# Relative-position bias taken relative to its clipped value, zeroing of an invisible quarter after the exponential, and value-projection biases added at evacuation

## The chip, the cores and the metric

The kernel runs on the 8 cores of one Trainium2 chip. Each core computes one sequence of the batch of 8, with no exchange between cores. The metric is the device time in microseconds of the slowest core. Every engine has its own instruction queue, in program order: TensorE (PE), VectorE (DVE), ScalarE (ACT), GpSimd (POOL) and SyncE (SP). DMAs are issued from POOL (those that convert f32 in memory to bf16 on the way) and from SP.

## What is computed

One encoder layer on x (2048 tokens of 1024 features per sequence): a SwiGLU feed-forward block, a token mixer, a second SwiGLU block, each with a norm ahead, a norm behind and a residual. The change lies in the mixer, and there in group B and in the two value projections:

```python
proj = h @ w_in + b_in                         # qa | ka | va | qb | kb | vb
# group B: 8 heads of 64; a query sees its own chunk of 64 tokens and the 8 before
rel_idx = clip(t - s, -128, 128) + 128         # t query, s key
s_B = q.k / 8 + rel_bias_b[head, rel_idx]      # invisible keys: -1e30
p = softmax(s_B)                               # group B has no sink
o_B = p @ v_B
```

For keys more than 127 tokens back the index is 256 for every query and key, so that the bias is one number per head. A softmax doesn't change when one number per head is taken from all its scores. Group A has windows of 3 chunks, a distance bias and a sink per head; only its value bias is touched.

## The kernel before, in words

The sequence is done in two halves of 1024 tokens, 8 tiles of 128 each. Per half: `gu_phase` (gate and up projections of the first block), `down_mix` (down projection, norm and residual of each tile, and the norm and transposes for the mixer), `mixer`, a second `gu_phase` for what the mixer has not yet done of the second block, and `down_final`. In the profiled execution the mixer lies at about 302 to 532 us in half 0 and 925 to 1169 us in half 1, and `down_mix` of half 0 at 216 to 302 us.

**Tables.** `load_tables` (L418, called after the last weight group of the first gate-and-up phase, near 217 us) sends three converting DMAs from POOL: MASK, EB (4 types of 8 heads by 128 by 128, bias of distances 0, -1, -2 and -4 tiles) and EA. `table_op` (L424, L425) runs for types 0 to 3 ahead of the evacuation of tiles 3 to 6 in `down_mix` (L1202) and makes EB = 8 x bias + mask in place, one DVE instruction of 1024 elements per type. The types -2 and -3 share one table; -4 also masks a quarter: keys 0 to 63 of the tile four back are invisible to queries 64 to 127.

**Projections.** `proj_V` (L720) makes the values of group B of one tile: 8 matmuls of 512 columns (L726) and a ninth (L728) of a ones matrix with the bias row, then a copy by ACT (L731) into VB. `proj_VA` (L735) is the same for group A with 128 columns (L741, L743), copied by DVE (L746). Each runs 8 times per half, tiles 0 to 3 ahead of the attention and 4 to 7 within it. `proj_T` (L712) makes queries and keys.

**Attention.** A unit pair `s_pair` (L875) is one key tile against one query tile for 8 heads in two PSUM banks: two matmuls of an identity with the table (L885, 512 columns each, `start=True`), then for group B 8 matmuls of 64 rows by 128 columns (L895; the two halves of the array's rows work side by side), for group A two of 512 columns (L889); then two exponentials by ACT (L901) into two of the 10 buffers PT. `pv_unit` (L912) multiplies each by the values (L923, four matmuls of 65 columns). Group B has key tiles 0 to -4, where they exist: 30 pairs in half 0 and 40 in half 1. Those at -2, -3 and -4 are 6, 5 and 4 in half 0 and 8 each in half 1: 39 in all, 12 of them at -4. When a query tile is done, `finalize` (DVE), then a chain of 13 steps on ACT, DVE, PE (L973, L988, L525) and POOL makes the output projection, norm, residual, and the next block's input.

**Order of the work.** `mixer` holds a planner that runs when the program is built. It keeps an estimated clock per engine (`Sched.model`, with `cost` given per operation) and puts next on PE whichever is ready first of: a chain step, the oldest waiting `pv_unit`, the next `s_pair` (while at most 8 units wait), or a filler: projections of tiles 4 to 7 (`early`, `mid`), then gate-and-up chunks of the second block (`gu_chunk`, L786), allowed only once tile 3 has left its chain. Dependencies become semaphore waits; a wait stops its engine's queue. After the last unit the remaining chunks run (the late part), and the down-projection weights (`wd_piece`) start to load. `save_kv` copies keys and values of tiles 4 to 7 by SP into KAP, KBP, VAP and VBP for half 1; before that VBP is unused.

## Time and profile before

| What | Value |
|---|---|
| Median of 3 runs | 1338.79 us (1337.23 to 1339.17) |
| Profiled execution | 1339.02 us, span of its slowest core 1337.5 us |
| Spans of the 8 cores | 1332.2 to 1337.5 us |
| Mean granted TensorE clock | 0.996 to 0.998 |
| Busy share of the span | PE 95%, ACT 33%, DVE 34%, POOL 14% |
| DMA | 148.25 MB moved, mean 111 GB/s |

The span runs from the first to the last instruction of a core; 1.5 us lie around it. A matmul of 512 columns is shown as 379 ns long, but matmuls overlap; what one costs in a stream is the distance of its start to the next one's.

### The profile page before, as it was taken

The page shows a single profiled execution, that of the slowest core. Times are in us where ns is not written, and L with a number is a line of the kernel's source. Part 1 is how long each engine was busy: PE and PEld are TensorE (multiplying, and loading weights), DVE is VectorE, ACT ScalarE, POOL GpSimd, SP SyncE. Part 2 cuts the span into 40 slices and gives each one's busy share as a digit, 9 for nine tenths or more (in the row PEclk, how much of TensorE's full clock was granted, in tenths as well). Part 3 has the DMA queues.
Part 4 walks back from the last instruction along what each step waited for, and adds up shares of the span by engine and source line. Part 5 has one row for each costly group of instructions (what it writes and reads, how often), then busy time and mean ns, then how long its engine had stood idle before and what let it go on. Part 6 is the DMA issues. An engine that isn't in the chain of part 4 may idle for free.

```text
span 1337.5 us, 21760 instructions; the slowest of 8 cores (1332.2 to 1337.5 us)
## 1 busy us (share of the span) xinstructions
PE 1272.5 (95%) x7941; PEld 606.3 (45%) x7941; DVE 456.9 (34%) x835; ACT 445.2 (33%) x902; POOL 188.0 (14%) x394
## 2 busy tenths in 40 slices
PE   2699999999999999999999999999999999999997
PEld 1344444554454444444444444444445444444443
DVE  2132112453463455212442212244135455512132
ACT  2241111333666552211432111143366654311111
POOL 3011101221121112101320001011011111200000
PEclk9999999999999999999999999999999999999999
DMA  9998977748236339983448674401613234999111
GB/s 176 172 202 152 171 120 122 137 84 150 41 57 134 73 66 167 173 158 131 149 152 167 113 126 85 78 1 34 109 27 66 53 67 93 164 165 160 32 48 63
DMA packets 32096, 148.25 MB, mean 111 GB/s; under 512 B 3274, under 2 KB 8567, under 8 KB 20344
## 3 DMA queue, kind: packets, MB, share of 16 engines
q0 software_dynamic: 26128, 129.64, 54.6%
q1 hardware_dynamic: 5864, 17.22, 3.8%
q8 instruction: 66, 1.08, 0.3%
q14 instruction: 38, 0.31, 0.1%
HBM read 258.36 MB, written 8.40 MB: 199 GB/s over the span
## 4 chain that ended last, share of the span: by engine, by line
PE 91%; DMA 4%; ACT 1%; issue 1%; DVE 1%; POOL 0%; DVEq 0%; ACTq 0%; another core or an unknown queue 0%; POOLq 0%
PE psall L677 21%; PE psall L636 17%; PE psall L639 17%; PE psall L786 10%; PE psall L712 6%; PE psall L988 4%; PE psall L885 3%; DMA RING<-w_gu 3%; PE psall L726 2%; PE psall L923 2%; PE psall L895 2%; PE psall L667 1%; DMA R<-w_ada 1%; PE psall L525 1%; PE psall L437 1%
## 5 line engine op out<-in xcount | busy, mean ns | idle before, releaser
L677 PE MATMUL psall<-R 128*128 128x512 bf16 x1320 | 288.6, 379 | 0.0
L636 PE MATMUL psall<-HT,RING 128*128 128x512 bf16 x928 | 220.9, 381 | 7.2 <-DMA RING<-w_gu 5.3
L646 DVE TENSOR_TENSOR R<-SG,psall 128x512 bf16<-128x512 f32 x136 | 93.5, 687 | 383.2 <-ACT SG L644 356.9
L639 PE MATMUL psall<-HT,RING 128*128 128x512 bf16 x928 | 219.9, 380 | 0.0
L644 ACT ACTIVATE SG<-psall 128x512 f32<-128x512 f32 x136 | 81.2, 597 | 376.6 <-PE psall L639 376.5
L677 PEld LDWEIGHTS psall<-R 128*128 128x128 bf16 x1320 | 128.3, 98 | 151.3
L786 PE MATMUL psall<-HT,RING 128*128 128x512 bf16 x640 | 146.9, 379 | 1.0 <-ACT HT L509 0.9
L636 PEld LDWEIGHTS psall<-HT,RING 128*128 128x128 bf16 x928 | 90.5, 98 | 116.5 <-issue 9.8
L639 PEld LDWEIGHTS psall<-HT,RING 128*128 128x128 bf16 x928 | 91.1, 98 | 110.3 <-issue 1.4
L901 ACT ACTIVATE R<-psall 128x512 bf16<-128x512 f32 x202 | 107.1, 599 | 44.1 <-PE psall L895 30.6
L561 ACT ACTIVATE SG<-psall 128x1024 bf16<-128x1024 f32 x32 | 32.8, 1024 | 188.6 <-PE psall L677 188.6
L712 PE MATMUL psall<-HT,RING 128*128 128x512 bf16 x416 | 94.7, 379 | 0.0
L786 PEld LDWEIGHTS psall<-HT,RING 128*128 128x128 bf16 x640 | 59.0, 98 | 68.7 <-issue 2.4
L484 POOL TENSOR_SCALAR ST<-ST 128x1 f32<-128x1 f32 (+1 forms) x108 | 25.1, 232 | 428.2 <-ACT SG L561 184.3
L569 DVE TENSOR_TENSOR XH<-psall,GG 128x1024 f32<-128x1024 f32 x32 | 39.1, 1222 | 133.3 <-ACT SG L561 133.3
L509 ACT ACTIVATE HT<-psall,COLA,GMOD 128x128 bf16<-128x128 bf16 (+1 forms) x180 | 68.7, 464 | 24.4 <-DVE COLA L442 15.7
L486 POOL TENSOR_TENSOR ST<-ST,NHALF 128x1 f32<-128x1 f32 (+1 forms) x108 | 70.4, 652 | 16.4 <-POOL ST L484 0.6
L285 POOL DMA_DIRECT2D RING<-w_gu x53 | 30.2, 573 | 283.1 <-PE psall L639 231.3
L593 DVE SCALAR_TENSOR_TENSOR X<-XH,ST,X 128x1024 f32<-128x1024 f32 x48 | 61.7, 1284 | 10.3 <-DVE XH L569 4.9
L988 PE MATMUL psall<-R,HT 128*128 128x512 bf16 x256 | 60.5, 379 | 0.0
L495 ACT ACTIVATE SG<-X 128x1024 bf16<-128x1024 f32 x40 | 42.2, 1056 | 51.4 <-DVE X L593 50.1
L712 PEld LDWEIGHTS psall<-HT,RING 128*128 128x128 bf16 x416 | 38.6, 98 | 45.1 <-issue 1.9
(131 smaller groups left out, 1051.5 us busy)
## 6 DMA issues: line engine op xcount, KB each, us to landing
RING<-w_gu POOLq DMA_DIRECT2D x53, 1024.0 KB, 9.9
R<-w_down POOLq DMA_DIRECT2D x44, 512.0 KB, 16.8
R<-w_ada POOLq DMA_DIRECT2D x10, 1024.0 KB, 20.5
RING<-w_in POOLq DMA_DIRECT2D x10, 1024.0 KB, 9.9
RING<-w_ada POOLq DMA_DIRECT2D x8, 1024.0 KB, 10.0
out<-X SPq DMA_DIRECT2D x16, 512.0 KB, 2.6
R<-w_gu POOLq DMA_DIRECT2D x5, 1024.0 KB, 54.9
X<-x POOLq DMA_DIRECT2D x8, 512.0 KB, 27.6
```

The lines of the kernel that those rows point to most:

```text
L486: S.op('pool', lambda e: e.tensor_tensor(out=ST[:, c3:c3 + n], in0=ST[:, c3:c3 + n], in1=NHALF[:, 0:n], op=ALU.pow), reads=k1 + [("nhalf", ...
L509: S.op('act', lambda e: e.activation(out=dst, in_=psrc, func=AF.Identity, bias=sh, scale=GMOD[:, s, k:k + 1]), reads=rd, writes=wkeys, cos ...
L593: S.op('dve', lambda e: e.scalar_tensor_tensor(out=X[:, t, :], in0=XH[:, xb, :], scalar=ST[:, c3:c3 + 1], in1=X[:, t, :], op0=ALU.mult, op ...
L636: e.matmul(PS[bG][:], lhsT=rb[:, k, jj * 128:(jj + 1) * 128], rhs=HT[:, k, tb * 512:(tb + 1) * 512], start=(k == 0), stop=(k == 7))
L639: ins = e.matmul(PS[bU][:], lhsT=rb[:, k, 256 + jj * 128:256 + (jj + 1) * 128], rhs=HT[:, k, tb * 512:(tb + 1) * 512], start=(k == 0), sto ...
L644: S.op('act', (lambda e, bG=bG, sgi=sgi: e.activation(out=SG[:, sgi, :], in_=PS[bG][:], func=AF.Silu)), reads=[ps_key(bG)], writes=[("sg", ...
L646: S.op('dve', (lambda e, bU=bU, sgi=sgi, j=j, tb=tb: e.tensor_tensor(out=AT[:, tb, j, :], in0=SG[:, sgi, :], in1=PS[bU][:], op=ALU.mult)), ...
L677: ins = e.matmul(PS[bk][:], lhsT=AT[:, t // 4, j, (t % 4) * 128:(t % 4 + 1) * 128], rhs=WD[:, j, hh * 512:(hh + 1) * 512], start=(j == 0), ...
L712: ins = e.matmul(PS[bank][:], lhsT=RING[:, slot, k, g * 128:(g + 1) * 128], rhs=HT[:, k, tb * 512:(tb + 1) * 512], start=(k == 0), stop=(k ...
L786: ins = e.matmul(PS[bank][:], lhsT=RING[:, slot, k, part * 256 + jj * 128:part * 256 + (jj + 1) * 128], rhs=HT[:, k, 0:512], start=(k == 0 ...
L901: S.op('act', (lambda e, r=r, pi=pi: e.activation(out=PT[pi], in_=PS[sb_[r]][:], func=AF.Exp, scale=0.125)), reads=[banks[r]], writes=[("p ...
L988: e.matmul(PS[bank][:], lhsT=HT[:, k, m * 128:(m + 1) * 128], rhs=WOUT[:, hh, k, :], start=(k == 0), stop=False)
```

## The change

It leaves the -2, -3 and -4 pairs without a table, takes from every bias of group B the head's value at index 256, clears the invisible quarter in PT with DVE after the exponentials, and adds the two value biases with DVE as it evacuates. The tables have 2 types, loaded as f32 into the space of VBP by SP; one DVE instruction subtracts the head's value and a second makes the bf16 table. The table operations go from tiles 3 to 6 to tiles 2 and 4, two instructions each. The arrays and DMA sources shrink to match.

```diff
     def load_tables():
         for i, (dst, src, key) in enumerate(((MASK[:], maskB_d, ("mask",)),
-                                             (EB[:].rearrange("p a h q -> p (a h q)"), rbT_d, ("eb",)),
                                              (EA[:].rearrange("p a h q -> p (a h q)"), biasA_d, ("ea",)))):
             S.op('pool', (lambda e, dst=dst, src=src: e.dma_start(out=dst, in_=src)), writes=[key], dma=("tab", i))
+        dma_sp(RB0[:], rb0_d.partition_broadcast(128), [("rb0",)], ch=("c", 20))
+        dma_sp(EBF, rbT_d[0], [("ebf",)], ch=("c", 21))
+        dma_sp(BV[:], brow_d[0, 0:640].partition_broadcast(128), [("bv",)], ch=("c", 23))
 
     def table_op(ty):
+        S.op('dve', lambda e: e.tensor_tensor(out=EBV, in0=EBV, in1=RB0[:].unsqueeze(2).broadcast_to([128, 8, 128]),
+                                              op=ALU.subtract), reads=[("rb0",), ("ebf",)], writes=[("ebf",)])
         S.op('dve', lambda e: e.scalar_tensor_tensor(
-            out=EB[:, ty, :, :], in0=EB[:, ty, :, :], scalar=8.0,
+            out=EB[:, ty, :, :], in0=EBV, scalar=8.0,
...
+        if ty == 0:
+            dma_sp(EBF, rbT_d[1], [("ebf",)], ch=("c", 22))
...
             def fn(e):
                 for k in range(8):
...
-                             start=(k == 0), stop=False)
-                return e.matmul(PS[bank][:], lhsT=ONES[:, :], rhs=BHL[:, 0:512], start=False, stop=True)
...
-            S.op('act', lambda e: e.copy(out=VB[:, t, :].rearrange("p (h e) -> p h e", e=65)[:, :, 0:64],
-                                         in_=PS[bank][:].rearrange("p (h d) -> p h d", d=64)),
-                 reads=[ps_key(bank)], writes=[("VB", t)], regions=("R2",))
+            S.op('dve', lambda e: e.tensor_tensor(out=VB[:, t, :].rearrange("p (h e) -> p h e", e=65)[:, :, 0:64],
+                                                  in0=PS[bank][:].rearrange("p (h d) -> p h d", d=64),
+                                                  in1=BV[:, 0:512].rearrange("p (h d) -> p h d", d=64), op=ALU.add),
+                 reads=[ps_key(bank), ("bv",)], writes=[("VB", t)], regions=("R2",))
...
-        tyB = {0: 0, -1: 1, -2: 2, -3: 2, -4: 3}
+        tyB = {0: 0, -1: 1}
...
-                for r in range(2):
+                plain = kind == "B" and ko not in tyB
+                for r in range(0 if plain else 2):
...
-                                           rhs=QBT[rows, j, tl], start=False, stop=(j == 3))
+                                           rhs=QBT[rows, j, tl], start=plain and j == 0, stop=(j == 3))
...
-            S.op('pe', fn, reads=rd + [("ea",), ("eb",), ("identb",)], writes=banks, regions=("R2",), cost=0.85)
+            S.op('pe', fn, reads=rd + [("ea",), ("eb",), ("identb",)], writes=banks, regions=("R2",), cost=0.36 if kind == "B" and ko not in tyB else 0.85)
...
+            if kind == "B" and ko == -4:
+                for r in range(2):
+                    pi = (u + r) % NPT
+                    S.op('dve', (lambda e, pi=pi: e.memset(PT[pi].rearrange("p (h q) -> p h q", q=128)[0:64, :, 64:128], 0.0)),
+                         writes=[("pt", pi)], regions=(PTR[pi],), cost=0.2)
...
-            if 3 <= t < 7:
-                table_op(t - 3)
+            if t in (2, 4):
+                table_op(t // 2 - 1)
```

`proj_VA` changes as `proj_V` does (no bias matmul; DVE's copy of 128 columns becomes an add of BV). The planner's costs of the two projections go from 1.95 to 1.73 and from 0.54 to 0.5. The copy into VBP by `save_kv` also waits for the table work in that space.

## Rows read from the trace of the kernel before

**Rows 1.** The page: busy time, share and instructions; the chain by engine.

```profile
PE 1272.5 (95%) x7941; PEld 606.3 (45%) x7941; DVE 456.9 (34%) x835; ACT 445.2 (33%) x902; POOL 188.0 (14%) x394
...
PE 91%; DMA 4%; ACT 1%; issue 1%; DVE 1%; POOL 0%; DVEq 0%; ACTq 0%; another core or an unknown queue 0%; POOLq 0%
```

**Rows 2.** Waits of PE over the span: total us, times, longest.

```profile
PE psall L437 <- DMA R<-w_ada: 10.1, 3, 5.1
...
PE psall L525 <- ACT R L901: 1.6, 1, 1.6
...
PE psall L923 <- DVE ST L940: 0.6, 1, 0.6
```

**Rows 3.** Busy time by stretch: length, PE, PEld, DVE, ACT, POOL, PEclk, DMA share.

```profile
1046.50:1061.50 15.00, 12.86 (x168) 6.61 (x167) 7.64 (x19) 12.90 (x30) 2.69 (x7) 1.00 0.38 72
338.00:498.50 160.50, 158.83 (x1324) 77.85 (x1325) 82.34 (x178) 96.33 (x207) 25.80 (x59) 1.00 0.38 72
961.00:1129.00 168.00, 164.78 (x1481) 81.22 (x1480) 78.44 (x166) 105.95 (x226) 24.72 (x57) 1.00 0.29 55
...
498.50:532.00 33.50, 32.00 (x166) 14.89 (x164) 19.73 (x34) 11.43 (x26) 8.52 (x18) 1.00 0.94 154
```

**Rows 4.** Groups by line and form: count, busy us, mean ns, idle before.

```profile
L885 PE MATMUL psall<-EB,IDENTB 128*128 128x512 bf16 x140 | 41.8, 380 | 0.0
...
L728 PE MATMUL psall<-BHL,ONES 128*128 128x512 bf16 x16 | 6.1, 379 | 0.0
...
L743 PE MATMUL psall<-BHL,ONES 128*128 128x128 bf16 x16 | 3.5, 219 | 0.0
```

**Rows 5.** PE in order of time, pairs of half 1: start, length, what.

```profile
1048.94 0.40 PE L895 MATMUL psall<-R 64*128 64x128 bf16 x8
...
1049.27 0.60 PE L885 MATMUL psall<-EB,IDENTB 128*128 128x512 bf16 x2
...
1049.80 0.40 PE L895 MATMUL psall<-R 64*128 64x128 bf16 x8
```

**Rows 6.** PE in order of time, value projection of half 0.

```profile
309.76 1.89 PE L726 MATMUL psall<-RING,HT 128*128 128x512 bf16 x8
...
311.49 0.38 PE L728 MATMUL psall<-BHL,ONES 128*128 128x512 bf16 x1
...
311.71 1.89 PE L726 MATMUL psall<-RING,HT 128*128 128x512 bf16 x8
```

**Rows 7.** Groups by line and form, on DVE and ACT.

```profile
L901 ACT ACTIVATE R<-psall 128x512 bf16<-128x512 f32 x202 | 107.1, 599 | 44.1 <-PE psall L895 30.6 <-PE psall L889 13.5
...
L593 DVE SCALAR_TENSOR_TENSOR X<-XH,ST,X 128x1024 f32<-128x1024 f32 x48 | 61.7, 1284 | 10.3 <-DVE XH L569 4.9 <-DVE XH L581 2.3 <-POOL ST L486 2.3
...
L581 DVE TENSOR_TENSOR XH<-psall,GG 128x512 f32<-128x512 f32 x32 | 22.0, 688 | 39.1 <-ACT SG L575 37.7 <-PE psall L895 1.2
...
L731 ACT CAST R<-psall 128x512 bf16<-128x512 f32 x16 | 9.4, 588 | 22.1 <-PE psall L728 22.1
...
L942 DVE TENSOR_TENSOR XH<-psall,ST 128x128 f32<-128x128 f32 x16 | 4.7, 292 | 1.7
...
L746 DVE CAST R<-psall 128x128 bf16<-128x128 f32 x16 | 3.8, 286 | 1.9 <-PE psall L743 1.9
...
L407 DVE MEMSET BHL<- 128x1664 bf16 x1 | 1.4, 1445 | 0.3 <-issue 0.3
...
L404 DVE MEMSET ONES<- 128x128 bf16 x1 | 0.2, 165 | 0.0
```

**Rows 8.** In order of time, one tile of `down_mix` with its table operation.

```profile
259.84 1.23 DVE L425 SCALAR_TENSOR_TENSOR EB<-EB,MASK 128x1024 bf16<-128x1024 bf16 x1
...
266.10 0.75 DVE L502 TENSOR_SCALAR XH<-X,ST 128x1024 bf16<-128x1024 f32 x1 [2.45 <-POOL ST L486]
...
270.15 0.61 PE L525 MATMUL psall<-IDENTB,XH 128*128 128x128 bf16 x8
```

**Rows 9.** In order of time, within the first stretch of rows 3.

```profile
1058.18 0.61 PE L525 MATMUL psall<-IDENTB,XH 128*128 128x128 bf16 x8 [1.55 <-ACT R L901]
```

**Rows 10.** Busy time by 10 us, columns as in rows 3: DMA share and GB/s last.

```profile
510.00:520.00 10.00, 10.00 (x48) 4.51 (x46) 4.59 (x7) 3.18 (x7) 1.59 (x4) 1.00 1.04 171
...
560.00:570.00 10.00, 10.00 (x48) 4.49 (x47) 2.06 (x3) 1.76 (x3) 0.53 (x1) 1.00 1.03 173
```

More of the change, by code:

```diff
@@ L156, in _const_tables @@
             biasA[:, ko, h, :] = np.where(valid, b, NEGM).astype(np.float32)
-    maskB = np.zeros((128, 4, 128), dtype=np.float32)
-    for ty, koff in enumerate((0, -1, -2, -4)):
+    maskB = np.zeros((128, 2, 128), dtype=np.float32)
+    for ty, koff in enumerate((0, -1)):
         dchunk = qc - (2 * koff + sc)
@@ L725, in fn @@
                 for k in range(8):
-                    e.matmul(PS[bank][:], lhsT=HT[:, k, t * 128:(t + 1) * 128], rhs=RING[:, slot, k, 0:512],
-                             start=(k == 0), stop=False)
-                return e.matmul(PS[bank][:], lhsT=ONES[:, :], rhs=BHL[:, 0:512], start=False, stop=True)
-            S.op('pe', fn, reads=ring_keys(idx) + [("HT", t, k) for k in range(8)] + [("ones",), ("bhi",), ("blo",)],
-                 writes=[ps_key(bank)], cost=1.95)
-            S.op('act', lambda e: e.copy(out=VB[:, t, :].rearrange("p (h e) -> p h e", e=65)[:, :, 0:64],
-                                         in_=PS[bank][:].rearrange("p (h d) -> p h d", d=64)),
-                 reads=[ps_key(bank)], writes=[("VB", t)], regions=("R2",))
+                    ins = e.matmul(PS[bank][:], lhsT=HT[:, k, t * 128:(t + 1) * 128], rhs=RING[:, slot, k, 0:512],
+                                   start=(k == 0), stop=(k == 7))
+                return ins
+            S.op('pe', fn, reads=ring_keys(idx) + [("HT", t, k) for k in range(8)], writes=[ps_key(bank)], cost=1.73)
+            S.op('dve', lambda e: e.tensor_tensor(out=VB[:, t, :].rearrange("p (h e) -> p h e", e=65)[:, :, 0:64],
+                                                  in0=PS[bank][:].rearrange("p (h d) -> p h d", d=64),
+                                                  in1=BV[:, 0:512].rearrange("p (h d) -> p h d", d=64), op=ALU.add),
+                 reads=[ps_key(bank), ("bv",)], writes=[("VB", t)], regions=("R2",))
         def proj_VA(tag, t, bank):
@@ L740, in fn @@
                 for k in range(8):
-                    e.matmul(PS[bank][:, 0:128], lhsT=HT[:, k, t * 128:(t + 1) * 128],
-                             rhs=RING[:, slot, k, 128:256], start=(k == 0), stop=False)
-                return e.matmul(PS[bank][:, 0:128], lhsT=ONES[:, :], rhs=BHL[:, 512:640], start=False, stop=True)
-            S.op('pe', fn, reads=ring_keys(idx) + [("HT", t, k) for k in range(8)] + [("ones",), ("bhi",), ("blo",)],
-                 writes=[ps_key(bank)], cost=0.54)
-            S.op('dve', lambda e: e.tensor_copy(out=VA[:, t, :].rearrange("p (h e) -> p h e", e=65)[:, :, 0:64],
-                                                in_=PS[bank][:, 0:128].rearrange("p (h d) -> p h d", d=64)),
-                 reads=[ps_key(bank)], writes=[("VA", t)], regions=("R2",), cost=0.25)
+                    ins = e.matmul(PS[bank][:, 0:128], lhsT=HT[:, k, t * 128:(t + 1) * 128],
+                                   rhs=RING[:, slot, k, 128:256], start=(k == 0), stop=(k == 7))
+                return ins
+            S.op('pe', fn, reads=ring_keys(idx) + [("HT", t, k) for k in range(8)], writes=[ps_key(bank)], cost=0.5)
+            S.op('dve', lambda e: e.tensor_tensor(out=VA[:, t, :].rearrange("p (h e) -> p h e", e=65)[:, :, 0:64],
+                                                  in0=PS[bank][:, 0:128].rearrange("p (h d) -> p h d", d=64),
+                                                  in1=BV[:, 512:640].rearrange("p (h d) -> p h d", d=64), op=ALU.add),
+                 reads=[ps_key(bank), ("bv",)], writes=[("VA", t)], regions=("R2",), cost=0.25)
         S.op('pool', lambda e: e.memset(VA.rearrange("p t (h e) -> p t h e", e=65)[:, :, :, 64:65], 1.0),
@@ L1169, in save_kv @@
                 (VBP[:], VB[:, 4:8, :], [("VB", t) for t in range(4, 8)] + [("vbones",)]))):
-            dma_sp(dst, src, [("kvp", i)], reads=keys, ch=("kv", i), regions=("R2",))
+            dma_sp(dst, src, [("kvp", i)] + ([("ebf",)] if i == 3 else []), reads=keys, ch=("kv", i), regions=("R2",))
     wd_late = {7: [8], 8: [9], 9: [10]}
```

26 lines of the change are left out of this document (16 added, 10 removed).

## The prediction, made before the changed kernel ran

> **What bounds the kernel now.** I read the page first. TensorE is busy 95% of the span and makes up 91% of the chain that ended last [rows 1]. So work taken from TensorE counts nearly in full, unless something else becomes late where it is taken away. I then read the waits of TensorE: the large ones lie outside the mixer, such as the 10.1 us for the adaLN weights early on; inside it the longest is 1.6 us, once, for an exponential, and waits of a `pv_unit` for VectorE come to 0.6 us [rows 2]. The stretches say the same. In the attention part of half 0 TensorE is busy 158.83 of 160.5 us, in half 1 164.78 of 168.0; ScalarE has 96.33 and 105.95 us there, VectorE 82.34 and 78.44 [rows 3]. The granted clock is 1.00 in all of them, the 2.4 GHz level. The reader is to see that the mixer is bound by TensorE with ScalarE at 60 to 63%, second and not close on average.
>
> On average isn't everywhere. Between 1046.5 and 1061.5 us half 1 has no filler: the projections are used up and tile 3 has not left its chain. There TensorE is busy 12.86 and ScalarE 12.90 of 15 us [rows 3], and the 1.55 us wait falls in it [rows 9]. That is the place where less work on TensorE may buy nothing.
>
> **The tables that go.** The 140 table matmuls of group B [rows 4] belong to 70 pairs, and 39 of these (15 in half 0, 24 in half 1) lose their two. What is one worth? The mean of 380 ns counts overlap. In a stream the ninth matmul of `proj_V` starts at 311.49 and the next one at 311.71 us, 0.22 us, and the eight before it take 1.73 us, 0.216 each [rows 6]. Two are worth 0.43. The pair shows 0.53 us from the first table matmul (1049.27) to the first L895 (1049.80) [rows 5], so 0.10 us is added on the way from matmuls of 128 rows to matmuls of 64 rows. After the change the L895 of a plain pair mostly follows an L923 or an L786, which use 128 rows, so I take the 0.10 us as staying: 39 x 0.43 = 16.8 us. If it went with the tables, it would be 39 x 0.53 = 20.7 us. Where two plain pairs follow one another, the way back is saved as well: 8 matmuls of L895 take 0.33 us to the next start [rows 5]. The planner decides how often, and I add nothing for it.
>
> The Trainium skill (TensorEngine Tiling, Key Properties) states that changing the tiling mode drains TensorE, while changing only the tile doesn't. The extra 0.10 us agrees with that. By this rule the drain hangs on the change of mode and stays as long as the neighbours use all rows, which gives the sum I use; without the rule the 20.7 us would stand.
>
> **The value biases.** 16 matmuls of 512 columns [rows 4] at 0.22 are 3.5 us [rows 6]. Those of 128 columns are a quarter: 16 x 0.055 = 0.9 us, an estimate by columns. Their evacuations: for group B ScalarE loses 16 x 0.588 us and VectorE gains 16 x 0.688 (a PSUM operand and an f32 row operand, like L581). For group A VectorE's 286 ns become about 292, like L942 [rows 7]. I cost this at nothing. Cover: in the first part four banks are in turn and a tile takes 1.73 us of TensorE against 0.69 of VectorE; in the attention VectorE is busy about half. If that cover were gone, a late bank would show as a wait of L726 or L712 for VectorE, up to 1 us each for a handful of tiles. ScalarE, the second limit, is relieved of 9.4 us.
>
> **The table work.** VectorE had four operations of 1.23 us, now it has four of the same 1024 elements; f32 input should leave them near 1.2, since L593 with two f32 inputs takes 1.284 [rows 7]. They come two at a time, at tiles 2 and 4. One such tile shows the slack: with one operation the scaled tile is ready at 266.85 (266.10 + 0.75), and TensorE's transposes that need it begin at 270.15 [rows 8]. A second operation takes 1.3 of the 3.3 us. I cost this at nothing; late next would be those transposes. Queues: POOL's loses the 2 MB (f32) read for EB and half of the mask, ahead of adaLN weights that are not late. SP's gains four DMAs. Three wait for nothing and go at about 217 us, over 20 us ahead of use. The fourth waits for VectorE at tile 2; behind it on SP stand only the gate rows and the copies of `save_kv`, which are due later, and its data is due two tiles (21 us) on. I cost the queues at nothing.
>
> **The clears.** 24 memsets of 64 partitions x 256 elements. Between the rows of 128 (165 ns) and 1664 elements (1445 ns) [rows 7] an element is 0.83 ns, so one is 0.27 us, 6.5 us of VectorE in all, beside TensorE. What they add is a wait. The memset stands in VectorE's queue at the place of the pair, and halts it until the exponential is done: behind it may wait gates (L581), residual adds, `finalize` and the chunks' products (L794). And the `pv_unit` now waits for VectorE, not ScalarE. From both sides: 0 if other work is ready, as up to 8 units may be pending; at most about 1.28 + 2 x 0.27 = 1.8 us per pair, if it sits behind a residual add with nothing to fill. A gain isn't excluded by order alone but has no cause here. I take 0.2 us for each of the 12 pairs, 2.4 us, near the lower end, because today's waits of L923 for VectorE are 0.6 us in the whole kernel [rows 2] and the planner knows of the dependency.
>
> **ScalarE's pace.** A pair needs 2 x 0.599 = 1.20 us of ScalarE [rows 7]. A plain pair now takes TensorE 0.86 - 0.43 = 0.43 us, plus its products. In the stretch without filler there are 7 pairs of group B, about 4 of them plain; their 4 x 0.43 = 1.7 us are lost. Fillers will also be used up somewhat earlier in both halves. I take 2.5 us in all; bounds 0 and half of the 16.8, 8.4 us.
>
> **DMA behind it.** From 500 to about 575 us the DMA engines are full (shares 1.04 and 1.03) with down and gate-up weights, though TensorE doesn't wait [rows 10]. The work between the issue of these loads and their use is not what is shortened: it lies behind the last unit. I cost this at nothing, provided as many chunks stay late; the planner caps the chunks within the attention in both kernels.
>
> **Sum.** Removed 16.8 + 3.5 + 0.9 = 21.2; given back 2.4 + 2.5 = 4.9; net 16.3 us. The profiled execution took 1339.0 us (span 1337.5, and 1.5 around it), within 0.3 us of the median. 1339.0 - 16.3 = 1322.7 us.
>
> **The rivals.** (a) All of it is kept, or the drain goes too: the fillers cover everything. 1339.0 - 21.2 = 1317.8, and with the drain (39 x 0.10 = 3.9 more) 1313.9. For it: TensorE hardly waits now, and ScalarE is relieved. Against it: the stretch of rows 9. Chance 0.17. (b) ScalarE sets the pace of runs of plain pairs and half of the table gain is lost: 21.2 - 8.4 - 2.4 = 10.4, so 1328.6 us. For it: 12.90 against 12.86 us in that stretch; against it: 60 to 63% over the whole attention [rows 3]. Chance 0.17. (c) Slower: the clears halt VectorE. In each of the 12 pairs at -4 the chain of VectorE steps behind the memset (gate, residual add, scaling), on which the transposes and the release of the fillers hang, would slip. Price per pair P; it decides from P = (21.2 - 2.5) / 12 = 1.6 us, against the upper bound of 1.8. At 1.8: 1339.0 - 21.2 + 2.5 + 21.6 = 1341.9 us. For it: a queue in order; against it: 8 pending units and VectorE half idle. Chance 0.02. (d) The change doesn't shorten TensorE's stream, because the planner's new order opens as many gaps as it closes: 1339 us. Against it: under 5 us idle in each attention part now. Chance 0.04. The forecast itself has 0.60.
>
> **How the numbers follow.** The forecast's own range by its bounds is 1319 to 1326. The range 1316 to 1330 takes in (a) down to some share of the drain and (b) with a little more; it leaves out the rest of (a), (c) and (d) and tails. A measurement of this kernel can tell 0.2%, 2.7 us. Faster by more: forecast, (a) and (b), 0.94. Within: 0.03, most of (d). Slower: 0.03, (c) and the rest of (d).
>
> **What would show it.** In the changed profile: L885 from EB x62 instead of x140, no L728 and L743; TensorE's busy time down by some 21 us; the attention parts shorter by about 6 to 7 us (half 0) and 9 to 10 (half 1), `down_mix` unchanged; 0.43 us from an L923 or L786 start to the L923 behind a plain pair's L895s. Waits of L923 for a memset summing to about 2.4 us, and waits for L901 to about 4. Wrong would be: L923 waiting for the memset by over 1 us a pair; waits of L636 or L786 for weights near 505 to 575 us; a wait of L525 in tiles 3 or 5 of `down_mix`; or a wait of L712 for a value evacuation.

## The result: 2.4 us faster, where 16 were forecast

| | Before | After |
|---|---|---|
| Median, 20 runs each | 1338.78 us | 1336.36 us (1334.47 to 1339.10) |
| Ratio, 95% interval | | 0.9984 [0.9978, 0.999] |
| Profiled execution | 1339.02 us, span 1337.5 | 1337.04 us, span 1335.5 |
| TensorE busy, slowest core | 1272.5 us | 1252.2 us |

The forecast was 1322.7 us with a range of 1316 to 1330; the measured time lies above it, and within the 0.2% that count as no change. In some executions the cores of a die run at a lower granted clock and take longer: every ratio in this document leaves these out, while the medians given beside the ratios are of all executions. The page of the changed kernel, busy time and chain by engine, answers to [rows 1]:

```profile
PE 1252.2 (94%) x7831; PEld 601.1 (45%) x7831; DVE 471.2 (35%) x875; ACT 436.0 (33%) x886; POOL 193.2 (14%) x393
...
PE 83%; DMA 9%; DVE 2%; issue 2%; ACT 2%; POOL 1%; DVEq 0%; ACTq 0%; POOLq 0%
```

TensorE does 20.3 us less (1272.5 to 1252.2) on the slowest core of each kernel, yet the span falls by 2.0. In the 1252.2 are matmuls at the low clock; core 3 goes from 1269.2 to 1247.1, 22.1 us less, where 21.2 were forecast. The share of DMA in the chain has gone from 4% to 9%. So the work was removed, and waits took its place, on the slowest core above all waits for DMAs. The next view, span and mean granted clock of each core, says that half of the cores lose far more than the others:

```profile
core 0: 1321.1 us, clock 0.998
core 1: 1329.9 us, clock 0.996
core 2: 1333.7 us, clock 0.992
core 3: 1319.2 us, clock 0.998
core 4: 1323.2 us, clock 0.996
core 5: 1332.0 us, clock 0.996
core 6: 1335.5 us, clock 0.992
core 7: 1321.0 us, clock 0.997
```

Core 3 spans 1319.2 us, 13.0 less than the fastest core of before (1332.2), and core 6 spans 1335.5. In every pair 0-1, 2-3, 4-5, 6-7 one core is fast and one slow. It isn't chance: in the 20 executions 78 of the 80 pairs lie more than 7 us apart (median 11.6), the faster cores of the pairs averaging 1322.1 us and the slower 1333.4. Of the kernel before, in 19 executions beside the first experiments, 2 of 76 pairs do (median 3.9; 1333.5 and 1337.5). The metric takes the slowest of eight, so it sees almost nothing of the gain.

Where does a slow core lose it? The table cuts each span at the start of the first or last matmul of a stage, as the trace has them in order of time. "Late" runs from the last `pv_unit` of a half to the second `gu_phase`.

| us | before, core 0 | after, core 3 (fast) | after, core 6 (slow) |
|---|---|---|---|
| to `down_mix` of half 0 | 216.4 | 212.1 | 215.0 |
| `down_mix`, half 0 / 1 | 87.4 / 79.1 | 87.4 / 79.1 | 87.4 / 79.1 |
| projections | 34.4 / 35.3 | 33.3 / 34.4 | 35.5 / 34.4 |
| attention | 155.7 / 168.3 | 150.8 / 158.8 | 150.8 / 158.8 |
| late | 38.2 / 40.0 | 39.4 / 41.3 | 46.1 / 45.7 |
| second `gu_phase` | 82.9 / 82.9 | 82.9 / 82.9 | 82.9 / 82.9 |

Attention takes 4.9 and 9.5 us less on all eight cores, the projections 1.1 and 0.9 less on core 3: 16.4 us, beside the forecast's net of 16.3. The late parts, whose instructions the change doesn't touch, give back 2.5 us on core 3 and 13.6 on core 6 (7.9 and 5.7).

That 16.4 meets 16.3 is in part luck, because work has also changed place. The gate-and-up matmuls of half 0, in the attention and in the late part (columns: length, PE busy (count), PEld busy (count), PEclk, DMA share, GB/s), before on core 0:

```profile
338.16:493.84 155.68, 41.74 (x176) 15.52 (x176) 1.00 0.39 74
493.84:532.08 38.24, 31.90 (x144) 13.91 (x144) 1.00 0.83 135
```

and after on core 3:

```profile
332.79:483.62 150.83, 39.87 (x168) 14.77 (x168) 1.00 0.38 70
483.62:523.00 39.38, 33.79 (x152) 14.59 (x152) 1.00 0.88 158
```

One chunk, 8 matmuls or 1.7 us, has left the attention of half 0 for the late part: 19 chunks are late there instead of 18. In half 1 it is 19 in both kernels. The waits of TensorE on core 6 (total us, times, longest) name what it waits for there:

```profile
PE psall L798 <- DMA RING<-w_gu: 8.9, 2, 4.5
...
PE psall L798 <- DVE SG L806: 2.2, 2, 1.1
PE psall L724 <- DMA RING<-w_in: 1.9, 2, 1.0
...
PE psall L941 <- DVE R L919: 1.3, 3, 0.5
```

L798 is the gate-and-up chunk (L786 of before). The same first line for cores 0 to 5 and 7 has 4.4, 6.9, 7.3, 2.2, 2.1, 7.6 and 3.7 us. L724 is `proj_T`: it waits for a load of `w_in` in the projections of half 0, on core 6 and also on cores 1 and 5 (1.3 and 1.8 us), where the kernel before waits 0.3 us on one core. In [rows 2] there is no wait of L786 for `w_gu`, but they are those of core 0. Three other cores of the same execution have one in half 1, of 0.4, 0.9 and 1.4 us (cores 2, 7 and 4); core 4:

```profile
PE psall L786 <- DMA RING<-w_gu: 1.4, 1, 1.4
```

So this load was at its limit before the change. Core 6 in order of time, half 0, whose last `pv_unit` is at 488.7 us (start, length, engine, what; the wait ahead in brackets):

```profile
497.25 0.57 POOL L498 TENSOR_TENSOR ST<-ST,NHALF 128x1 f32<-128x1 f32 x1
...
498.93 0.72 POOL L498 TENSOR_TENSOR ST<-ST,NHALF 128x2 f32<-128x2 f32 x1
...
499.60 0.92 POOL L288 DMA_DIRECT2D RING<-w_gu  x1
500.52 1.32 POOL L619 DMA_DIRECT2D R<-w_down  x2
501.83 0.55 POOL L288 DMA_DIRECT2D RING<-w_gu  x1
502.35 1.61 POOL L619 DMA_DIRECT2D R<-w_down  x3
...
524.00 8.13 PE L798 MATMUL psall<-HT,RING 128*128 128x512 bf16 x24 [4.43 <-DMA RING<-w_gu]
```

and the same block on the fast core 3:

```profile
496.75 0.55 POOL L288 DMA_DIRECT2D RING<-w_gu  x1
...
514.96 5.34 PE L798 MATMUL psall<-HT,RING 128*128 128x512 bf16 x24 [0.46 <-DMA RING<-w_gu]
```

Two things are to be seen. The second ring load is issued at 501.83 us and needed at 519.57 (524.00 - 4.43). Ahead of it stand the ring load of 499.60 and the two pieces of 500.52; with its own bytes that is 1.05 + 1.05 + 1.05 = 3.15 MB (a ring load is 1.05 MB as written, a piece half of that). By the rates of the windows below, 125 GB/s until 510 us and 168 after, they take 8.2 + 12.6 = 20.8 us, an estimate. The block that needs it starts 22.2 us after its issue. And 24 matmuls take 8.13 us instead of 5.34: after the wait the granted clock has fallen. The windows of core 6, columns as in [rows 3], show both:

```profile
500.00:510.00 10.00, 10.00 (x60) 5.05 (x59) 7.82 (x15) 3.19 (x7) 3.96 (x7) 1.00 0.76 125
510.00:520.00 10.00, 9.57 (x45) 4.12 (x43) 4.85 (x8) 3.39 (x7) 1.59 (x4) 1.00 1.04 168
520.00:530.00 10.00, 6.00 (x15) 2.21 (x16) 1.79 (x3) 0.82 (x3) 1.38 (x3) 0.66 1.02 170
```

and those of core 7, the other core of its pair, where the block waits 1.36 us:

```profile
500.00:510.00 10.00, 10.00 (x48) 4.57 (x47) 4.89 (x8) 1.80 (x5) 0.00 (x0) 1.00 1.04 198
510.00:520.00 10.00, 8.64 (x41) 3.75 (x39) 5.64 (x8) 3.24 (x7) 2.96 (x7) 1.00 1.02 166
```

PEclk 0.66 in 520 to 530 us is a mix of the 2.4 and the 1.2 GHz level; TensorE had run at 1.00 until it waited. Of the 6.7 us between core 6 and core 3 in this late part, 4.0 are the longer wait (4.43 - 0.46) and 2.8 the slower matmuls (8.13 - 5.34). In half 1 core 6 waits 4.50 us, and 24 matmuls take 7.03 us. The Trainium skill (TensorE: Matmul & The Clock Gate, on how the oscillation bites in real kernels) describes such a fall of the clock driven by DMA waits; the rows agree, the number here being the 2.8 us.

Why is the load late now, when it was early enough before? By the trace of both kernels, in us after the last `pv_unit`:

| | ring loads issued | pieces issued | second load needed | from issue to need |
|---|---|---|---|---|
| before, half 0 | 4.7, 11.5 | 5.4, 9.2, 12.1, 12.6, 13.1 | 30.2 | 18.7 |
| before, half 1 | 9.3, 13.3 | 1.4, 9.9, 10.4, 13.8, 14.3 | 32.0 | 18.7 |
| after, half 0 | 10.9, 13.1 | 0.7, 11.8, 12.6, 13.7, 14.2, 14.7 | 30.9 | 17.7 |
| after, half 1 | 11.2, 13.4 | 0.8, 12.1, 12.9, 13.9, 14.4, 15.0 | 30.9 | 17.5 |

The units of the last tile take TensorE less time, so the chain steps of tiles 6 and 7 (residual, square, root) fall further behind the last unit. On POOL their roots (L498 in the rows of core 6) stand ahead of the first ring load. So the bytes ahead of the second are issued within 2.2 us of it instead of 4.0 (half 1) or 6.8 (half 0), and five pieces go out with the two loads within 3 us, where half 1 of before has four within 5, while the time from issue to need is 1.0 and 1.2 us shorter. From issue to landing the second load took 16.6 and 18.6 us on core 0 of the kernel before, 17.8 and 18.9 on core 3 of the change, 21.8 and 21.6 on core 6. That is the theory which the experiments had to test.

### The profile page after: what moved, and what is told of

Its sections match the earlier page's. It is cut to its first block, busy times and chain, and to the rows that moved or that the text cites. A ratio compares the mean times of both kernels' runs of the same rounds, so it can differ in the third digit from the quotient of the medians.

```text
span 1335.5 us, 21613 instructions; the slowest of 8 cores (1319.2 to 1335.5 us)
## 1 busy us (share of the span) xinstructions
PE 1252.2 (94%) x7831; PEld 601.1 (45%) x7831; DVE 471.2 (35%) x875; ACT 436.0 (33%) x886; POOL 193.2 (14%) x393
## 4 chain that ended last, share of the span: by engine, by line
PE 83%; DMA 9%; DVE 2%; issue 2%; ACT 2%; POOL 1%; DVEq 0%; ACTq 0%; POOLq 0%
PE psall L689 21%; PE psall L648 17%; PE psall L651 17%; PE psall L798 7%; DMA RING<-w_gu 6%; PE psall L724 6%; PE psall L1006 3%; PE psall L898 2%; PE psall L941 2%; PE psall L738 2%; DMA R<-w_ada 1%; PE psall L679 1%; PE psall L537 1%; PE psall L908 1%; DMA RING<-w_in 1%
## 5 line engine op out<-in xcount | busy, mean ns | idle before, releaser
L648 PE MATMUL psall<-HT,RING 128*128 128x512 bf16 x928 | 220.6, 381 | 7.1 <-DMA RING<-w_gu 5.4
L689 PEld LDWEIGHTS psall<-R 128*128 128x128 bf16 x1320 | 128.3, 98 | 151.3
L798 PE MATMUL psall<-HT,RING 128*128 128x512 bf16 x640 | 151.7, 388 | 11.6 <-DMA RING<-w_gu 8.9
L648 PEld LDWEIGHTS psall<-HT,RING 128*128 128x128 bf16 x928 | 90.5, 98 | 116.5 <-issue 9.8
L724 PE MATMUL psall<-HT,RING 128*128 128x512 bf16 x416 | 94.8, 379 | 3.9 <-DMA RING<-w_in 1.9
L798 PEld LDWEIGHTS psall<-HT,RING 128*128 128x128 bf16 x640 | 60.0, 100 | 83.6 <-issue 20.5
L573 ACT ACTIVATE SG<-psall 128x1024 bf16<-128x1024 f32 x32 | 32.8, 1024 | 186.7 <-PE psall L689 186.7
L498 POOL TENSOR_TENSOR ST<-ST,NHALF 128x1 f32<-128x1 f32 (+1 forms) x108 | 73.9, 684 | 16.4 <-POOL ST L496 0.8
L724 PEld LDWEIGHTS psall<-HT,RING 128*128 128x128 bf16 x416 | 38.7, 98 | 49.1 <-issue 6.0
## 6 DMA issues: line engine op xcount, KB each, us to landing
R<-w_ada POOLq DMA_DIRECT2D x10, 1024.0 KB, 20.8
```

The costliest lines, as they stand in the source:

```text
L498: S.op('pool', lambda e: e.tensor_tensor(out=ST[:, c3:c3 + n], in0=ST[:, c3:c3 + n], in1=NHALF[:, 0:n], op=ALU.pow), reads=k1 + [("nhalf", ...
L648: e.matmul(PS[bG][:], lhsT=rb[:, k, jj * 128:(jj + 1) * 128], rhs=HT[:, k, tb * 512:(tb + 1) * 512], start=(k == 0), stop=(k == 7))
L689: ins = e.matmul(PS[bk][:], lhsT=AT[:, t // 4, j, (t % 4) * 128:(t % 4 + 1) * 128], rhs=WD[:, j, hh * 512:(hh + 1) * 512], start=(j == 0), ...
L724: ins = e.matmul(PS[bank][:], lhsT=RING[:, slot, k, g * 128:(g + 1) * 128], rhs=HT[:, k, tb * 512:(tb + 1) * 512], start=(k == 0), stop=(k ...
L798: ins = e.matmul(PS[bank][:], lhsT=RING[:, slot, k, part * 256 + jj * 128:part * 256 + (jj + 1) * 128], rhs=HT[:, k, 0:512], start=(k == 0 ...
```

## The experiments

The rivals to it: the clears, or the value part, cost the gain; or the late part suffers from something else in the changed code, to which the weight loads are only a witness. All ratios are to the kernel before on the same chip, with 95% intervals.

**The pieces later.** `w_down` is loaded by `wd_piece`, one per two late chunks. Here all of them start four chunks later, once in the changed kernel and once in that of before.

```diff
-                if wdq[0] % 2 == 0 and wdq[0] <= 16:
-                    wd_piece(1, wdq[0] // 2 - 1)
+                w = wdq[0] - 4
+                if w > 0 and w % 2 == 0 and w <= 16:
+                    wd_piece(1, w // 2 - 1)
...
-        for q in range(wdq[0] // 2, 8):
+        for q in range(max(wdq[0] - 4, 0) // 2, 8):
```

> The changed kernel; in the late part of each mixer the down-projection pieces (w_down) begin four chunks later, so that the two gate-and-up loads have the DMA engines to themselves. Theory 1 (late weights): the change does save some 15 us, as the free cores of the changed kernel show (spans 1319 to 1323 us), and the slowest core loses 7 to 14 us of it because L798 waits for a w_gu load and TensorE then runs at the lower clock for some us. Then the wait is gone, all eight cores lie within 6 us, and the time is 1322 us (1320 to 1325). Theory 2 (the spread of the cores is something else, such as a clock that falls whatever the waits are): 1336 us and the cores still 12 us or more apart. Theory 3 (clears and VectorE take the gain): 1333 us or more on every core.

> The same edit on the kernel before, as the control. Theory 1: nothing waited for weights there, so the time stays within 2 us of 1339. If the later pieces were worth something by themselves, it would fall by 5 us or more, and the first run would have to be read against that.

Changed kernel: 1334.78 us, 0.9955 [0.9944, 0.9967], where 1322 was expected. Before: 1339.83 us, 0.9993 [0.9982, 1.0003]. The first gained 3.9 us (0.0029 x 1339) over the change, far from the whole loss. TensorE's waits on its slowest core (core 7) tell why:

```profile
PE psall L648 <- DMA RING<-w_gu: 8.8, 3, 4.1
PE psall L798 <- DMA RING<-w_gu: 0.5, 1, 0.5
```

The late parts have lost most of their waits (38.8 to 40.7 us in half 0, 39.4 to 41.5 in half 1), and the second `gu_phase` (L648) has gone from 82.9 to between 83.5 and 87.6. The wait moved with the bytes. One early wait of L648, in the first feed-forward block, is in the kernel before too (4.0 to 5.6 us on its cores) and belongs to none of this.

**Each part alone.** Tables only keeps the tables, the clears and the planner's cost for plain pairs, with the value projections of before. Value biases only puts the new `proj_V` and `proj_VA` into the kernel before; BV is bf16 there, loaded by a converting DMA from POOL, and BHL is cut to its last 1024 columns to make room.

The edit of tables only against the changed kernel, for `proj_V` (value biases only has it the other way round):

```diff
-        dma_sp(BV[:], brow_d[0, 0:640].partition_broadcast(128), [("bv",)], ch=("c", 23))
...
+                return e.matmul(PS[bank][:], lhsT=ONES[:, :], rhs=BHL[:, 0:512], start=False, stop=True)
...
-            S.op('dve', lambda e: e.tensor_tensor(out=VB[:, t, :].rearrange("p (h e) -> p h e", e=65)[:, :, 0:64],
-                                                  in0=PS[bank][:].rearrange("p (h d) -> p h d", d=64),
-                                                  in1=BV[:, 0:512].rearrange("p (h d) -> p h d", d=64), op=ALU.add),
+            S.op('act', lambda e: e.copy(out=VB[:, t, :].rearrange("p (h e) -> p h e", e=65)[:, :, 0:64],
+                                         in_=PS[bank][:].rearrange("p (h d) -> p h d", d=64)),
```

> The changed kernel with the value biases done by matmul and their evacuations as before: the tables, the shorter B pairs and the clears alone. The planner's order behind the last unit is then the one of half 1 of the kernel before, with tile 6's transposes ahead of the first late load. Theory 1: no wait for w_gu of over 1 us, the gain is 16.8 less some 4: 1326 us (1323 to 1329), cores within 7 us. If any shortening of the attention brings the wait, whatever the order: 1332 us or more and cores 12 us apart.

> The kernel before with the value biases added by VectorE at evacuation and no bias matmul in the value projections; tables as before. (For room the bias rows are bf16 and the row for the output bias is kept without the value part.) It takes 4.4 us from TensorE. Its order behind the last unit is that of the changed kernel in half 0 (tile 7's root ahead of the first late load, tile 6's transposes later) and that of the kernel before in half 1. Theory 1: a wait for w_gu in half 0 alone, of 1 to 4 us on some cores, with the lower clock behind it: free cores 4 us faster, the slowest as before, 1335 to 1339 us. If the order is not the cause: 1334.5 us with all cores alike.

Tables only: 1328.07 us, 0.9905 [0.988, 0.9929]. Value biases only: 1344.38 us, 1.0031 [1.002, 1.0042], slower than before although 4.4 us of matmuls are gone. Late parts of tables only: 39.0 us in half 0 on four cores (40.6 to 44.6 on the others), 38.9 in half 1 on six. Of value biases only: 40.8 to 46.6 and 38.9 to 42.7. Slowest cores of both, waits of TensorE, first tables only (core 1), then value biases only (core 6):

```profile
PE psall L797 <- DMA RING<-w_gu: 2.8, 2, 1.6
```

```profile
PE psall L789 <- DMA RING<-w_gu: 7.1, 2, 5.1
```

Tables only came near its 1326 us, but not without waits: its slower cores wait up to 2.8 us for the load. Value biases only missed its 1335 to 1339. So the value part shows the same late load without any table touched. It isn't the tables as such that make the load late, but how the order of work around it falls out; and taking 4.4 us from TensorE can cost 0.3%. The traces show the order. In half 0 of value biases only the two ring loads go out 11.0 and 13.2 us after the last unit, as in the change, with 17.7 us to the need, and core 1 waits 5.6 us. In its half 1, and in both halves of tables only, they go out at 9.3 and 13.3, as in half 1 of before, with 18.7 us, and on half of the cores or more the wait is nil or under 1 us. Attention in tables only takes 149.6 and 157.0 us on every core, 3.0 less in sum than in the full change, though TensorE has 8 bias matmuls of either kind more to do in it.

**No clears.** The condition of the memsets is made false. This kernel leaves out the clearing of the invisible quarter.

```diff
-            if kind == "B" and ko == -4:
+            if False:
```

> The changed kernel without the clears, so that keys 0 to 63 of the tile four back are seen by queries 64 to 127 (this part of the computation is left out). The prediction priced them at 2.4 us. If that holds, the attention parts are 150.0 and 157.2 us instead of 150.8 and 158.8 and the late parts keep their waits, so the time is 1 to 3 us below the changed kernel. If the clears halt VectorE as the slower rival had it: 10 us or more come back, all in the attention parts.

1336.28 us, 0.9976 [0.9958, 0.9994], not to be told from the change. Attention takes 151.3 (153.0 on three cores) and 157.6 us: 0.5 more and 1.2 less, where 0.8 and 1.6 less were expected. The rival of the clears falls.

**The pieces sooner, in the kernel before.** If the queue ahead of the ring load sets the late part, crowding it must cost the kernel before, where nothing else is changed: one piece with each of the first eight late chunks.

```diff
-                if wdq[0] % 2 == 0 and wdq[0] <= 16:
-                    wd_piece(1, wdq[0] // 2 - 1)
+                if wdq[0] <= 8:
+                    wd_piece(1, wdq[0] - 1)
...
-        for q in range(wdq[0] // 2, 8):
+        for q in range(min(wdq[0], 8), 8):
```

> The kernel before, with one w_down piece behind each of the first eight late chunks instead of behind every second one. Nothing else changes, TensorE's work and order are those of before. Theory 1: this alone makes the wait: L786 waits 2 to 8 us for w_gu in both late parts (38.2 and 40.0 us become 42 to 48), the lower clock follows on the cores with the longer waits, and the time is 1347 to 1356 us. If DMA order didn't matter: 1341 us.

1362.09 us in two executions, 1.0161 [1.0139, 1.0183]: slower by 21.6 us, more than expected. Attention is as before; the late parts take 45.8 to 48.7 and 51.0 to 54.5 us. Waits of TensorE on core 4:

```profile
PE psall L786 <- DMA RING<-w_gu: 19.2, 2, 11.1
```

The low clock covers 17 to 24 us of a core behind these waits, which the expectation had undercounted. The time from issue to need is that of before (18.8 us), and the load takes 24 to 31. Nothing of the changed code is needed for such a loss: the queue alone makes it, in the old code.

**All the weights later.** To follow the wait that e1 had only moved, the three groups of down weights loaded within `gu_phase` were moved back too, in the changed kernel and in tables only.

```diff
-    wd_late = {7: [8], 8: [9], 9: [10]}
+    wd_late = {11: [8], 13: [9], 15: [10]}
```

(with the four chunks' delay of e1 in both)

> The changed kernel with the late pieces of w_down four chunks later, as in e1, and the last three pieces (8, 9, 10) moved behind the groups 11, 13 and 15 of the gate-and-up phase, where e1 showed new waits for w_gu (gu0 84 to 88 us instead of 82.9). Theory 1 (the DMA queue is full from the last unit on, and TensorE waits for whichever load stands behind a piece): late parts of about 39 us and gate-and-up phases of 82.9 us on all cores, no time at the lower clock in them, and 1323 to 1327 us on a chip where the kernel before takes 1340.9 (ratio 0.987 to 0.990). If the loads are late because of the other cores' traffic and not of the order: the waits stay on the same three or four cores and the ratio stays near 0.9955.

> The same two moves of w_down on the kernel with the table part of the change alone (e3). Free cores of e3 show attention parts of 149.6 and 157.0 us, shorter than the changed kernel's 150.8 and 158.8 although TensorE has 4.4 us more to do, and projection parts 0.9 us longer. Theory 1: late parts near 38.5 us and no waits; ratio 0.985 to 0.988, the same as e8 or 1 to 3 us better. Rival: the value biases on VectorE are worth their 4.4 us, and e8 is 2 us or more better than this.

1338.35 us, 0.9977 [0.9966, 0.9988], and 1332.19 us, 0.9933 [0.9911, 0.9954]: both far from the 0.985 to 0.990 expected, no better than the change and than tables only (whether the second is worse the intervals can't tell). The second `gu_phase` takes 84.3 to 91.2 and 83.8 to 91.1 us. Windows of e8's slowest core, DMA share and GB/s last:

```profile
500.00:510.00 10.00, 10.00 (x60) 5.05 (x59) 7.44 (x14) 3.80 (x10) 4.95 (x9) 1.00 0.53 92
560.00:570.00 10.00, 10.00 (x48) 4.58 (x47) 2.06 (x3) 1.79 (x3) 0.00 (x0) 1.00 0.35 74
580.00:590.00 10.00, 10.00 (x48) 4.51 (x47) 2.06 (x3) 1.79 (x3) 0.53 (x1) 1.00 1.01 162
600.00:610.00 10.00, 10.00 (x48) 4.53 (x47) 1.79 (x3) 1.79 (x3) 1.27 (x2) 1.00 1.04 174
```

The share was 0.53 and 0.35 where the slowest core of the change has 0.76 and 1.02, and the bytes came back later as a full queue. Delay doesn't remove bytes.

**Fewer bytes.** That left the direct test: take bytes away instead of moving them. Of each down weight of the second block only 256 of 1024 columns are loaded, in both kernels, so that their outputs lack the rest of this product; every instruction stays in its place.

```diff
-        S.op('pool', lambda e: e.dma_start(out=WD[:, 2 * g:2 * g + 2, :], in_=wd_d[f][g]),
+        S.op('pool', lambda e: e.dma_start(out=WD[:, 2 * g:2 * g + 2, 0:(256 if f == 1 else 1024)],
+                                            in_=wd_d[f][g][:, :, 0:(256 if f == 1 else 1024)]),
```

> The changed kernel, but each w_down piece of the second block loads only the first 256 of its 1024 columns (the rest of that weight is left out, the matmuls run as before). Every instruction and its order are those of the changed kernel; only the traffic from the last unit on is less. Theory 1 (with its refinement that the two cores of a pair 0-1, 2-3, 4-5, 6-7 take bandwidth from each other, since in 78 of 80 pairs of the 20 runs their spans differ by over 7 us): late parts of 38.8 and 39.4 us on all cores as in the free cores of e1, gate-and-up phases of 82.9, no time at the lower clock behind the beginning, cores within 7 us, 1322 to 1326 us. If the slow cores of the pairs are slow for another reason: 1336 us.

> The same reduced pieces in the kernel before, as the control (the same part of the weight is left out). Theory 1: no load was late there but for 0 to 1.6 us on some cores in the second late part, so 0 to 2 us faster than the kernel before. The ratio of e12 to this one is then what the change is worth without the contention: 0.988, that is 16 us.

Changed kernel: 1324.60 us, 0.9888 [0.9864, 0.9911]. Before: 1338.29 us, 0.9989 [0.9978, 1.0]. The same cut is worth 12.9 us to the changed kernel (0.9984 to 0.9888) and at most 1.5 to that of before, whose interval reaches 1.0. Without the crowd the change is worth 13.5 us (0.9989 - 0.9888, of 1339). Pairs of cores lie 2.5 to 5.8 us apart again, no low clock is left between the first 216 us and the last 9, and the late parts take 38.8 (39.6 on one core) and 39.4 (39.9) us. The spans of the slowest and the fastest core:

```profile
core 1: 1322.9 us, clock 0.996
...
core 4: 1316.7 us, clock 0.998
```

and core 1's windows where core 6 of the change had 168 and 170 GB/s:

```profile
510.00:520.00 10.00, 10.00 (x48) 4.55 (x47) 4.86 (x7) 2.46 (x6) 1.74 (x4) 1.00 1.10 178
520.00:530.00 10.00, 9.46 (x51) 4.39 (x49) 5.62 (x12) 3.74 (x8) 1.53 (x3) 1.00 0.36 76
```

Here the second load of the changed kernel goes out no earlier and is needed as soon (17.1 to 17.5 us behind its issue, on the six cores with complete records), but it lands after 14.2 to 17.8 us. This is the experiment that settles it: most of what the change lacks of its 16 us is the bytes of the down weights around the ring load. Some 2.8 us of the forecast's 16.3 stay missing between these two kernels; the wait for `w_in` is still there (1.1 us on core 1), and the rest is not located. Why the place of the load in the queue moved is read from the traces, and the run after this one bears on it.

**The old costs in the planner.** The order is made by estimates; does it depend on the new ones? The changed kernel with the costs of before:

```diff
-            S.op('pe', fn, reads=rd + [("ea",), ("eb",), ("identb",)], writes=banks, regions=("R2",), cost=0.36 if kind == "B" and ko not in tyB else 0.85)
+            S.op('pe', fn, reads=rd + [("ea",), ("eb",), ("identb",)], writes=banks, regions=("R2",), cost=0.85)
```

(and 1.95 and 0.54 for the two value projections)

> The changed kernel with the planner's costs of before (0.85 us for every pair, 1.95 and 0.54 for the value projections), so that only the planned order differs. In half 0 the first late load then goes out ahead of tile 7's root, in half 1 the order behind the last unit is that of the changed kernel. Theory 1: half 0's late part loses its wait or most of it (39 to 41 us instead of 39.4 to 46.1), half 1's keeps it (41 to 46), and the attention parts stay within 1.5 us of 150.8 and 158.8: 1330 to 1336 us.

1332.83 us, 0.9947 [0.9927, 0.9966]: the same work in another order, 5.0 us better than the change by the ratios. The late part of half 0 takes 37.1 us on all eight cores, so the wait is gone there; in half 1 it stays (41.1 to 46.7). Waits of TensorE on core 3:

```profile
PE psall L798 <- DMA RING<-w_gu: 4.9, 1, 4.9
```

Attention pays for it with 1.2 and 1.8 us. In half 0 the planner has gone back to the order of before: 22 chunks within the attention and 18 late, the ring loads at 4.2 and 11.6 us, 18.7 us to the need. In half 1 it has kept that of the change (17.7 us), and there the wait stays. So with the changed work in it, each half follows its order. An order by luck, then: worse estimates gave a better place to one load.

**A better version.** Tables only with the pieces two chunks later:

```diff
+                w = wdq[0] - 2
```

(else as in e1)

> The table part alone (e3), with the w_down pieces two chunks later and nothing else moved: between e3, whose slower core of each pair waits in the late parts (40 to 44.6 us), and e9, where the waits went into the gate-and-up phase. The DMA engines are full here, so a move only changes which load is late. Theory 1: about the same as e3, 1325 to 1330 us, ratio 0.988 to 0.992; below 0.988 if the order alone was at fault.

1327.54 us, 0.9912 [0.9897, 0.9926]. That is the same as tables only at 0.9905; both beat before by 0.9% and the change by some 10 us. Pairs of cores still lie up to 10.3 us apart, so some of the late load remains.

## Why the prediction was wrong

**The tables and biases (removed 21.2).** Right in size: TensorE is busy 22.1 us less on core 3. In tables only the attention has 18.6 us less of it, 1.7 of them moved with the chunk, so that 16.9 are the tables, forecast at 16.8. The 0.10 us on the way to matmuls of 64 rows did stay: the first L908 of a plain pair starts 0.13 us after the last L941, and L941 matmuls start 0.03 us apart. Groups by form answer to [rows 4] and [rows 7]:

```profile
L898 PE MATMUL psall<-EB,IDENTB 128*128 128x512 bf16 x62 | 18.5, 379 | 0.0
L742 DVE TENSOR_TENSOR R<-psall,BV 128x512 bf16<-128x512 f32 x16 | 11.1, 692 | 16.0 <-PE psall L738 16.0
L919 DVE MEMSET R<- 64x256 bf16 x24 | 6.5, 272 | 8.5 <-ACT R L914 8.5
L757 DVE TENSOR_TENSOR R<-psall,BV 128x128 bf16<-128x128 f32 x16 | 3.5, 281 | 0.0
L435 DVE SCALAR_TENSOR_TENSOR EB<-VBP,MASK 128x1024 bf16<-128x1024 f32 x2 | 2.5, 1226 | 0.2
L433 DVE TENSOR_TENSOR VBP<-VBP,RB 128x1024 f32<-128x1024 f32 x2 | 2.5, 1225 | 0.3 <-issue 0.3
```

62 are left of 140; the memset takes 0.272 us (0.27 forecast), the evacuations 0.692 (0.688) and 0.281 (0.292), the table operations 1.23 (near 1.2). `down_mix` is unchanged at 87.4 us, as costed.

**The clears and ScalarE's pace (given back 2.4 and 2.5).** Too small, and for other reasons. TensorE in the attention parts (columns as in [rows 3]), before on core 0 and after on core 3:

```profile
338.16:493.84 155.68, 154.17 (x1301) 75.64 (x1302) 78.30 (x167) 94.70 (x204) 25.10 (x57) 1.00 0.39 74
960.83:1129.12 168.29, 165.07 (x1485) 81.44 (x1486) 78.44 (x166) 106.07 (x226) 24.72 (x57) 1.00 0.29 55
```

```profile
332.79:483.62 150.83, 144.59 (x1255) 72.85 (x1256) 80.81 (x177) 91.86 (x199) 25.36 (x57) 1.00 0.38 70
950.88:1109.67 158.79, 153.13 (x1429) 78.78 (x1430) 82.67 (x185) 103.19 (x221) 25.24 (x56) 1.00 0.32 58
```

Busy time falls by 21.5 us, the chunk of 1.7 included, and idle time (length less PE busy) rises from 4.7 to 11.9: 7.2 us given back, where 4.9 were forecast for the whole kernel. This is also why half 0 became only 4.9 us shorter and not 6 to 7. That the whole comes out at 16.4 all the same is luck: the moved chunk hides in the attention's part of it. Core 0 of the kernel with fewer bytes, where the load isn't late, has 16.4 us less in projections, attention and late parts together, because other waits in its late parts shrank by as much as the chunk added. Waits for memsets (L941 for L919) are 1.3 us in all, not 2.4, and without the clears the idle time is 11.7. Neither part of the change makes it alone: the idle time is 5.9 us in tables only, with the same clears and the same ScalarE, and 4.7 in value biases only. So it comes with both together and the order the planner then makes: on core 3 nine waits sum to 7.2 us in half 0 where the kernel before has 2.5, the longest of them for a copy of `proj_T` ahead of `proj_V` (L738 for L713, 1.3 us). How much is the evacuation moving to VectorE and how much the order, no run separates.

**DMA behind it (cost nothing).** This is the step that failed. It read: "The work between the issue of these loads and their use is not what is shortened: it lies behind the last unit". The bytes are indeed unchanged. But the issue isn't fixed to the last unit: it is fixed to POOL's queue, in which the roots of tiles 6 and 7 stand ahead, and to the place of the pieces beside it. 1.0 and 1.2 us less from issue to need (18.7 to 17.7 and 17.5), with the bytes ahead of it issued closer to it, opened a wait in each late part. The late parts grew by 13.6 us on the slow core: the two waits are 8.9, the slow matmuls behind them 2.8 and 1.7, the chunk more is 1.7, and 1.5 are other waits that went. The step's proviso, "provided as many chunks stay late", did not hold either: 19 instead of 18 in half 0. And that TensorE doesn't wait for these loads was read on one core, whose load of half 1 landed 18.6 us after its issue with 18.7 allowed; three others waited already. Full DMA engines and no slack mean that any shift of issue against need is a wait. The step also lacked the price of the wait's follower, the low clock, 2.8 us for one wait. The `w_in` load of the projections, late on three cores by 1.3 to 1.9 us, was not looked at.

**The rivals.** (a) and (b) are about the size of the gain in attention. (a) had no waits there, and 7.2 us were given back; (b) lost half of the table gain to ScalarE, and in tables only none of it is missing beyond 1.2 us of idle time. (c) fell with the no-clears run. (d), the planner's order opening as many gaps as it closes, comes nearest in its number (1339 us) and had 0.04; the order did open gaps, but those in the attention take back a third of what was removed there (7.2 of 21.5 us), and the rest of the loss is in the late parts, most of it on half of the cores. The list of what would show it wrong had the right place: waits of L786 for weights near 505 to 575 us. No rival was priced from it, and the range, built of the others, didn't reach. How the narrower range of 1319 to 1326 follows from the bounds 0 and 8.4 us the prediction doesn't show.

**Eight cores as one.** The sum was made on one core's profile. The loss is on one core of each pair, and the metric is the maximum: the mean of the eight spans is 1327.0 us in the profiled execution, 7.8 below before's 1334.8, while the largest, which counts, is 2.0 below before's.

## What to carry to other kernels

Where a queue of loads is full and nothing waits for it, measure for each load, on every core, the time from issue to need against the time it takes; a change that shortens the compute ahead of it can turn that slack into a wait as large as the gain, and the clock that falls behind the wait adds to it. Ask of every DMA in an in-order queue what stands ahead of it there, and whether that moves. When the metric is the slowest of several cores, look at all their spans first; and try the parts of a change one by one, since here tables only gives 0.9905 and both parts together 0.9984.

## What the runs showed of the hardware

**The later core of a pair gets its loads later.** Cores 7 and 6 in the same 5 us of the program, 16 to 21 us after the last unit, columns as in [rows 3]:

```profile
499.93:504.93 5.00, 5.00 (x25) 2.26 (x24) 3.91 (x8) 0.90 (x2) 0.00 (x0) 1.00 1.00 205
504.70:509.70 5.00, 5.00 (x25) 2.26 (x24) 3.91 (x8) 0.90 (x2) 0.00 (x0) 1.00 1.01 162
```

Both have full DMA engines, and core 7 moves 205 GB/s, core 6 162. In each pair of the change and in both halves the second ring load takes longer on the later core (20.3 to 21.8 us against 17.8 to 19.7). In the profiled executions of the change, of tables only and of the old costs, the slower core of each of the 12 pairs is the one that came later to `down_mix` of half 0 (215.0 against 212.4 us for cores 6 and 7). The Trainium skill (HBM Reference, in its opening) says that a pair of NeuronCores shares one HBM; the pairs 0-1, 2-3, 4-5, 6-7 in the spans agree with that. That sharing is what makes the second core's load late is argued from these rows, and no run here has one core of a pair at rest, so it stays open.

**A wait costs more than its length.** 4.43 us without work were followed by 24 matmuls at 0.34 us each instead of 0.22. In the pieces-sooner run there were 17 to 24 us of low clock behind such waits per core.
